# Plain float32 on two column halves for the output projection and the MLP of a hybrid decoder layer

## The chip, the cores and the metric

One Trainium2 chip, all 8 cores. Each core computes 64 of the 512 sequence rows of the layer's output and reads all weights from HBM itself. The metric is the device time in microseconds of the slowest core. Engines: PE is TensorE (matmul), with PEld its weight loads; DVE is VectorE, ACT ScalarE, POOL GpSimd, SP SyncE, whose queue issues nearly all transfers.

## The reference

All arrays are float32: x is 1 x 512 x 1024, w_in 1024 x 2560, w_out 1024 x 1024, w_mlp_up 1024 x 4096, w_mlp_down 4096 x 1024.

```python
u = rms_norm(h, norm1_g[l])
z = u @ w_in[l]
q, k, v, xl, gl = jnp.split(z, splits, axis=-1)
...                      # rope on q, k
attn = dilated_attention(q, k, v).reshape(B, S, ATTN_WIDTH)
lru = rg_lru_branch(xl, gl, ...)
mixed = jnp.concatenate([rms_norm(attn, attn_out_g[l]),
                         rms_norm(lru, lru_out_g[l])], axis=-1)
h = h + mixed @ w_out[l]
u = rms_norm(h, norm2_g[l])
f = jnp.square(jax.nn.relu(u @ w_mlp_up[l]))
h = h + f @ w_mlp_down[l]
return rms_norm(h, final_g)
```

## The kernel before

The weights come as a stream of 46 units of 128 x 2048 float32 (1 MB each), in the order of use: 10 for the input projection (K, Q, GL, XL, V, two each), 4 for the output projection (UNIT_OUT = 10), 32 for the MLP (UNIT_MLP = 14). SP's queue issues them in that order (load_unit, L228); each waits until its place in SBUF, a "raw" slot (raw_slot, L52), is free.

Nearly all products are float32 in two parts. ACT copies a unit to w_hi in the rounded type fp32r (split_hi, L666), DVE subtracts it from the unit into w_lo (split_lo, L906); four pairs w_hi, w_lo take turns. The raw slot is free again when w_lo is done. Activations are held in the same way: mix, u2 and f have 2 x 64 columns, the hi parts of the core's 64 rows and then their lo parts. So one matmul with 128 columns of weights loaded into PE gives both parts, in the upper and the lower 64 partitions of PSUM, and each block of 128 weight rows needs two matmuls, one against w_hi and one against w_lo (own_passes, L356). The two halves of PSUM are added later: through the matrix sel, which has two stacked identities, or at the end by a copy and an addition.

The MLP runs in 8 panels of 512 hidden columns. up(j) multiplies u2 by 8 blocks of w_mlp_up into one bank; ACT scales it into z_rows; turn_up(j) (via turn_own, L462) turns it with sel in four small matmuls, put in the middle of up(j + 1); ACT applies relu and square; DVE writes the lo part of f. down(j) multiplies 4 blocks of f by both 512-column ranges of w_mlp_down and accumulates in two banks over all panels. The order is up 0, up 1, up 2, down 0, up 3, down 1, and so on to up 7, down 5, down 6, down 7 (PANELS). Before down(0) carry_h (L564) puts h into the accumulators; before down(6) spread_row (L365) spreads the final gain over partitions. keep_warm (L588) runs matmuls on ones.

The output projection (output, L507) does the four blocks of the recurrence's half and then those of attention. After it PE turns x and z (turn_x, turn_z), sums the row halves (L540), and begins up(0); the row norm of h (DVE L1133, ACT L844, POOL L339, L289, L285: rstd2) is needed only where ACT evacuates up(0) (L855). After the last down come the addition of halves (DVE L1153, L1156), the final norm and the store.

On each engine the program order is the order written in its block; ACT and DVE have the splits of units placed between their other work, by hand ahead of the MLP and by the PANELS loops in it. unit_used, step_done, up_done and down_done say when PE has finished with a unit (wait_unit_released, L208).

Of the kernel before, what the change touches and what calls it, by code (L numbers as in the profile page):

```python
# [19 lines left out]
P = 128  # L20
COLS = 512
# [13 lines left out]
RAW_OWN, RAW_KEYS, RAW_COLUMNS, RAW_ROWS, RAW_SLOTS = 3, 4, 5, 9, 11  # L35
# [31 lines left out]
def unit_parts(n):  # L67

    return 2 if n >= UNITS - 3 else 1
# [10 lines left out]
def layer_kernel(nc, x_rows, x_own, w_stream, params_in, gate_w_in, norm1_g, final_g,  # L80
# [5 lines left out]
    with ctx:  # L86
# [7 lines left out]
        w_hi = [sb(f"w_hi{s}", [P, UNIT], f32r) for s in range(SLOTS)]  # L94
        w_lo = [sb(f"w_lo{s}", [P, UNIT], f32r) for s in range(SLOTS)]
# [22 lines left out]
        def place(name, width, *tenants):  # L118

            given = []  # L120
            for group in tenants:
# [18 lines left out]
        xs, normed, raw_rows0, raw_rows1, gate_r, gate_i, decay_a, mix, branch_sq, u2, h, y_out, z_rows, relu, f_full, h_gained = place(  # L140
# [4 lines left out]
            [("mix", [P, KB, 2 * OWN], f32r), ("branch_sq", [P, KB, 2, OWN])],  # L145
            [("u2", [P, KB, 2 * OWN], f32r), ("h", [P, D_MODEL]), ("y_out", [P, D_MODEL]), ("z_rows", [P, 2, COLS]),
             ("relu", [P, 2, 4 * OWN]), ("f_full", [P, 2, 4 * OWN]), ("h_gained", [P, KB, OWN])])
# [3 lines left out]
            [("f", [P, D_FF // P, 2 * OWN], f32r)])  # L151
# [3 lines left out]
        raw += [raw_own, raw_keys, *raw_columns, raw_rows0, raw_rows1]  # L155

# [36 lines left out]
        lru_hi, att_hi, lru_ready, att_ready = sem("lru_hi"), sem("att_hi"), sem("lru_ready"), sem("att_ready")  # L193
        out_done, att_scaled, out_evac = sem("out_done"), sem("att_scaled"), sem("out_evac")
        h_summed, h_ready, h_sq_done, rstd2_ready = sem("h_summed"), sem("h_ready"), sem("h_sq_done"), sem("rstd2_ready")
        h_turned, h_gain_done, u2_hi_done, u2_ready = sem("h_turned"), sem("h_gain_done"), sem("u2_hi_done"), sem("u2_ready")
        up_done, z_evac, sel_done, relu_done = sem("up_done"), sem("z_evac"), sem("sel_done"), sem("relu_done")
        f_hi_done, squared, f_ready, down_done = sem("f_hi_done"), sem("squared"), sem("f_ready"), sem("down_done")
# [25 lines left out]
        def _(sp):  # L224
# [3 lines left out]
            def load_unit(n):  # L228
                before = raw_previous(n)
                if before is not None:  # L230
                    sp.wait_ge(lo_done, 2 * (before + 1))
                elif raw_slot(n) == RAW_OWN:
                    sp.wait_ge(step_done, STEP_GL + 1)
                elif raw_slot(n) == RAW_KEYS:
                    sp.wait_ge(scores_done, PAIRS)
                elif RAW_COLUMNS <= raw_slot(n) < RAW_ROWS:

                    sp.wait_ge(step_done, STEP_V + raw_slot(n) - RAW_COLUMNS)
                elif raw_slot(n) >= RAW_ROWS:
                    sp.wait_ge(row_normed, TILES)  # L240
# [109 lines left out]
        def _(pe):  # L350
# [10 lines left out]

            def wait_unit(n, halves=2):
                pe.wait_ge(lo_done, 2 * n + halves)

# [177 lines left out]
            def up(j, i):  # L542
                b = bank(UP_BANKS[j % 2])
                if j >= 2:
                    pe.wait_ge(z_evac, j - 1)
                for kb in range(KB):
                    n, k = UNIT_MLP + 2 * i + kb // 4, kb % 4
                    if k == 0:
                        wait_unit(n)
                    last = own_passes(b, u2[:, kb, :], n, slice(k * COLS, (k + 1) * COLS), kb == 0, kb == KB - 1)  # L550
# [13 lines left out]
            def carry_h():  # L564

                pe.wait_ge(h_ready, 2)
                for hf in range(2):
                    pe.matmul(bank(DOWN_BANKS[hf]), ident[0:OWN, :], h[0:OWN, hf * COLS:(hf + 1) * COLS], start=True, stop=False)  # L568

            def down(j, i):  # L570
# [3 lines left out]
                for q in range(4):  # L574
                    kb = 4 * j + q
                    n, k = UNIT_MLP + 2 * i + q // 2, q % 2
                    if unit_parts(n) == 2:
                        wait_unit(n, 1 + k)
                    elif k == 0:
                        wait_unit(n)  # L580
# [77 lines left out]
        def _(act):  # L658
# [7 lines left out]
            def split_hi(n, halves=1, which=(0, 1)):  # L666
# [4 lines left out]
                for e in which[:halves]:  # L671
                    if n == UNITS - 1 and e:
                        act.wait_ge(last_half_in, 16)
# [106 lines left out]
            split_hi(10)  # L780
# [4 lines left out]
            split_hi(11)  # L785
# [20 lines left out]
            def branch_hi(first_kb, par, done):  # L806
                for c in range(CB):
                    act.activation(mix[:, first_kb + c, 0:OWN], branch[:, first_kb + c, :], ACT.Copy,
                                   scale=params[:, par + c:par + c + 1]).then_inc(done, 1)

            split_hi(12)
# [4 lines left out]
            branch_hi(CB, PAR_LRU_G, lru_hi)  # L816
# [6 lines left out]
            branch_hi(0, PAR_ATT_G, att_hi)  # L823
            branch_square(0, att_sq_done)
            split_hi(13)
            split_hi(14)
            split_hi(15, 2)
            split_hi(16, 2, (0,))

# [5 lines left out]
            split_hi(16, 2, (1,))  # L835
            for hf in range(2):
                act.wait_ge(h_gain_done, hf + 1)
                act.activation(u2[:, 4 * hf:4 * hf + 4, 0:OWN], h_gained[:, 4 * hf:4 * hf + 4, :], ACT.Copy).then_inc(u2_hi_done, 1)
            split_hi(17)
# [17 lines left out]
            def activate(j):  # L857
# [4 lines left out]
                act.activation(f[:, 4 * j:4 * j + 4, 0:OWN], relu[:, j % 2, :].rearrange("p (k s) -> p k s", s=OWN),  # L862
                               ACT.Square).then_inc(f_hi_done, 1)
                if j >= 2:
                    act.wait_ge(f_ready, j - 1)
                act.activation(f_full[:, j % 2, :], relu[:, j % 2, :], ACT.Square).then_inc(squared, 1)


            evacuated = 0
            for i, (kind, j) in enumerate(PANELS):  # L870
                if kind == "down" and j == FF_PANELS - LAG:
                    activate(FF_PANELS - 1)
                for n in (UNIT_MLP + 2 * (i + 1), UNIT_MLP + 2 * (i + 1) + 1):
                    if UNIT_MLP + 3 < n < UNITS:
                        split_hi(n, unit_parts(n))
                    if i and PANELS[i - 1][0] == "up" and evacuated == PANELS[i - 1][1]:
                        evacuate_up(evacuated)
                        evacuated += 1
                if kind == "up" and j >= 1:
                    activate(j - 1)  # L880
# [16 lines left out]
        def _(dve):  # L897
# [128 lines left out]
            def branch_lo(first_kb, par, hi, done):  # L1026
                for c in range(CB):
                    dve.wait_ge(hi, c + 1)
                    dve.scalar_tensor_tensor(mix[:, first_kb + c, OWN:2 * OWN], branch[:, first_kb + c, :], params[:, par + c:par + c + 1],
                                             mix[:, first_kb + c, 0:OWN].bitcast(f32), ALU.mult, ALU.subtract).then_inc(done, 1)  # L1030

# [46 lines left out]
            split_lo(10)  # L1078
# [4 lines left out]
            split_lo(11)  # L1083
# [7 lines left out]
            branch_lo(CB, PAR_LRU_G, lru_hi, lru_ready)  # L1091
# [3 lines left out]
            dve.wait_ge(att_evac, 2)  # L1095
            branch_lo(0, PAR_ATT_G, att_hi, att_ready)
            split_lo(12)
            branch_mean(0, LRU, lru_summed, lru_mean)
            split_lo(13)
# [152 lines left out]
```

## Time and profile before

| | us |
|---|---|
| Median of 3 runs (211.13 to 214.66) | 212.94 |
| Span of the profiled execution, slowest core | 210.3 |
| Spans of the 8 cores in it | 206.8 to 210.3 |
| PE busy in it | 189.4 |
| DVE busy | 163.2 |
| ACT busy | 147.0 |
| POOL busy | 39.9 |
| HBM read | 52.59 MB, 251 GB/s over the span |

The span goes from the first to the last instruction of the core; the measured time of an execution also holds what lies around it. Busy time counts instructions in execution; matmuls are pipelined, so the spacing of their starts, not their length, says how fast they go. Plain float32 matmuls appear as two instructions each. A granted clock of 1.00 is TensorE at 2.4 GHz, 0.50 at 1.2 GHz; between them it is a mean over the stretch.

### The profile page before, as it was taken

What the parts mean: (1) busy time and instruction counts of PE and PEld (TensorE: products, weight loads), DVE (VectorE), ACT (ScalarE), POOL (GpSimd) and SP (SyncE); (2) the same over time, 40 slices, a digit from 0 to 9 for tenths busy, and PEclk for the clock granted to TensorE, in tenths of its full rate; (3) what the DMA queues carried; (4) which work ended last, traced back from release to release, by engine and by line L of the source; (5) the groups of instructions that cost most, each with busy time, mean ns of one, the idle gap of its engine ahead of it and who ended that gap; (6) DMA issues with size and microseconds to landing.
All of it is one profiled execution on the core that took longest, in us unless ns stands there. A gap on an engine that the chain in (4) does not pass through costs nothing. (4 is left out here: it accounts for less than half of the span.)

```text
span 210.3 us, 2424 instructions; the slowest of 8 cores (206.8 to 210.3 us)
## 1 busy us (share of the span) xinstructions
PE 189.4 (90%) x878; PEld 150.4 (72%) x878; DVE 163.2 (78%) x174; ACT 147.0 (70%) x177; POOL 39.9 (19%) x52
## 2 busy tenths in 40 slices
PE   8299999989999999999799993999999999999930
PEld 8298888868776767888688873768886868776720
DVE  0138697789978959969895693879899999999560
ACT  2258886775163687985886474898899999997231
POOL 1102829998200000000042044000000000000001
PEclk9859999999999999999979996699999999998896
DMA  5999999999240546859959939999999999996002
GB/s 144 238 348 342 338 313 307 321 343 343 92 171 30 203 159 240 234 204 327 304 182 314 277 87 290 335 305 295 324 321 344 352 346 343 352 336 227 0 0 51
DMA packets 8414, 53.01 MB, mean 252 GB/s; under 512 B 1105, under 2 KB 1233, under 8 KB 2642
## 3 DMA queue, kind: packets, MB, share of 16 engines
q1 hardware_dynamic: 7794, 51.65, 75.1%
q0 software_dynamic: 320, 1.05, 1.7%
q10 hardware_dynamic: 288, 0.16, 0.3%
q8 instruction: 7, 0.11, 0.2%
q14 instruction: 5, 0.04, 0.1%
HBM read 52.59 MB, written 0.26 MB: 251 GB/s over the span
## 5 line engine op out<-in xcount | busy, mean ns | idle before, releaser
L912 DVE TENSOR_TENSOR w_lo<-raw,w_hi 128x2048 fp32r<-128x2048 f32 (+1 forms) x53 | 104.6, 2006 | 11.8 <-ACT w_hi L675 11.6
L675 ACT ACTIVATE w_hi<-raw 128x2048 fp32r<-128x2048 f32 (+1 forms) x53 | 87.6, 1681 | 7.1 <-PE ps L360 2.3
L359 PE MATMUL ps<-w_hi,u 128*128 128x512 f32 x64 | 27.5, 429 | 1.5 <-DVE w_lo L912 1.5
L359 PE MATMUL ps<-w_hi,f 128*128 128x512 f32 x64 | 26.8, 418 | 0.0
L360 PE MATMUL ps<-w_lo,f 128*128 128x512 f32 x64 | 26.1, 408 | 0.0
L360 PE MATMUL ps<-w_lo,u 128*128 128x512 f32 x64 | 26.1, 408 | 0.0
L352 PE MATMUL ps<-w_hi,u 128*128 128x512 f32 x48 | 20.0, 416 | 0.0
L339 POOL TENSOR_TENSOR sum_sq<-sum_sq 128x1 f32<-128x1 f32 (+1 forms) x2 | 2.5, 1258 | 87.7 <-ACT z_att L889 76.2
L354 PE MATMUL ps<-w_hi,u 128*128 128x512 f32 x48 | 18.9, 393 | 0.0
L353 PE MATMUL ps<-w_lo,u 128*128 128x512 f32 x48 | 18.7, 390 | 0.0
L285 POOL TENSOR_TENSOR rstd<-mean_sq,minus_half 128x1 f32<-128x1 f32 (+1 forms) x8 | 8.2, 1027 | 54.7 <-DVE mean_sq L1023 54.2
L359 PEld LDWEIGHTS ps<-w_hi,u 128*128 128x128 f32 x64 | 12.8, 199 | 6.1 <-issue 3.0
L359 PEld LDWEIGHTS ps<-w_hi,f 128*128 128x128 f32 x64 | 12.6, 197 | 5.7 <-issue 1.6
L360 PEld LDWEIGHTS ps<-w_lo,f 128*128 128x128 f32 x64 | 12.6, 197 | 2.7
L360 PEld LDWEIGHTS ps<-w_lo,u 128*128 128x128 f32 x64 | 12.7, 199 | 2.4
L352 PE MATMUL ps<-u,w_hi 128*128 128x512 f32 x32 | 13.3, 415 | 0.6 <-DVE w_lo L912 0.6
L591 PE MATMUL ps<-ones 128*128 128x128 f32 x74 | 12.3, 340 | 1.0 <-POOL ones L280 1.0
L354 PE MATMUL ps<-u,w_lo 128*128 128x512 f32 x32 | 12.7, 395 | 0.0
L353 PE MATMUL ps<-u,w_hi 128*128 128x512 f32 x32 | 12.6, 395 | 0.0
L591 PEld LDWEIGHTS ps<-ones 128*128 128x128 f32 x74 | 11.9, 255 | 1.0 <-POOL ones L280 1.0
L920 DVE SCALAR_TENSOR_TENSOR normed<-xs,rstd,gain 128x1024 f32<-128x1024 f32 x4 | 5.1, 1278 | 9.6 <-DMA gain<-norm_g_dram 9.6
L305 POOL TENSOR_SCALAR hidden<-mask,params 128x512 f32<-128x512 f32 x4 | 11.7, 2945 | 3.8 <-DMA mask<-pad_mask_dram 3.8
(149 smaller groups left out, 308.2 us busy)
## 6 DMA issues: line engine op xcount, KB each, us to landing
raw<-w_stream_dram SPq DMA_DIRECT2D x45, 1024.0 KB, 9.5
xs<-x_rows_dram SPq DMA_DIRECT2D x4, 512.0 KB, 13.1
raw<-w_stream_dram SPq DMA_DIRECT2D x2, 512.0 KB, 16.2
gain<-norm_g_dram SPq DMA_DIRECT2D x1, 512.0 KB, 8.4
gate_w<-gate_w_dram POOLq DMA_DIRECT2D x1, 512.0 KB, 6.7
xo<-x_own_dram SPq DMA_DIRECT2D x1, 512.0 KB, 6.6
mask<-pad_mask_dram POOLq DMA_DIRECT2D x1, 256.0 KB, 6.1
out_rows_dram<-y_out SPq DMA_DIRECT2D x2, 128.0 KB, 2.4
```

Of the source, the lines that this page charges most:

```text
L285: pool.tensor_tensor(rstd[0:rows, col:col + 1], mean_sq[0:rows, col:col + 1], minus_half[0:rows, :], ALU.pow)\
L305: pool.tensor_scalar(hidden[:, c, :], mask[:, :], params[:, PAR_CONV_B + c:PAR_CONV_B + c + 1], None, ALU.mult)\
L339: then(pool.tensor_tensor(sum_sq[0:rows, col:col + 1], sum_sq[0:rows, col:col + 1], sum_sq[0:rows, col + 1:col + 2], ALU.add))
L352: pe.matmul(dst, a_hi, b_hi, start=first, stop=False)
L353: pe.matmul(dst, a_hi, b_lo, start=False, stop=False)
L354: return pe.matmul(dst, a_lo, b_hi, start=False, stop=last)
L359: pe.matmul(dst, act, w_hi[s][:, cols], start=first, stop=False)
L360: return pe.matmul(dst, act, w_lo[s][:, cols], start=False, stop=last)
L591: pe.matmul(bank(b, P), ones[:, :], ones[:, :], start=True, stop=True)
L675: act.activation(w_hi[n % SLOTS][:, part], raw[raw_slot(n)][:, part], ACT.Copy).then_inc(hi_done, 2 // halves)
L912: dve.tensor_tensor(w_lo[s][:, part], raw[raw_slot(n)][:, part], w_hi[s][:, part].bitcast(f32), ALU.subtract)\
L920: dve.scalar_tensor_tensor(normed[:, n % 2, :], xs[:, t, :], rstd[:, t:t + 1], gain[:, :], ALU.mult, ALU.mult)\
```

## The change

The output projection and the MLP use the raw units directly, as plain float32. mix, u2 and f hold the 64 rows once, unsplit. Even blocks of 128 rows of weights go to PE's upper column half and PSUM partitions 0 to 63, odd blocks to the lower half and partitions 64 to 127 (own_half). The two halves are added where hi and lo were added before. The splits of units 10 to 45 go from ACT and DVE, as do the lo parts of mix, u2 and f. The space of the four w_hi, w_lo pairs becomes eight more raw slots once units 6 to 9 are done, so there are 19; from unit 12 on a slot is free when PE has finished with the unit in it.

```diff
-    return (0, 1, 5, 4, 6, 2, 7, 3, 8)[(n - UNIT_V - 4) % 9]
+    if n < UNIT_OUT + 4:
+        return n - UNIT_OUT - 2
+    return (15, 16, 17, 18, 4, 5, 6, 7, 8, 11, 12, 13, 14, 2, 3, 0, 1)[(n - UNIT_OUT - 4) % 17]
...
             def load_unit(n):
                 before = raw_previous(n)
-                if before is not None:
+                if before is not None and before < UNIT_OUT:
                     sp.wait_ge(lo_done, 2 * (before + 1))
+                elif before is not None:
+                    wait_unit_released(sp, before)
...
+                elif raw_slot(n) >= RAW_HALVES:
+                    last_split = UNIT_XL + 2 if raw_slot(n) < RAW_HALVES + 4 else UNIT_XL
+                    wait_unit_released(sp, last_split + (raw_slot(n) - RAW_HALVES) // 2 % 2)
...
+            def own_half(b, e, act, n, cols, first, last):
+
+                return pe.matmul(bank(b)[e * OWN:(e + 1) * OWN, :], act, raw[raw_slot(n)][:, cols], start=first, stop=last)
...
+            def wait_raw(n):
+                pe.wait_ge(raw_in[raw_slot(n)], 16 * (raw_uses(n) + 1))
...
                     for hf in range(2):
-                        last = own_passes(bank(into[hf]), mix[:, kb, :], n, slice((2 * k + hf) * COLS, (2 * k + hf + 1) * COLS),
-                                          i == 0, i == CB - 1)
+                        last = own_half(into[hf], i % 2, mix[:, kb, :], n, slice((2 * k + hf) * COLS, (2 * k + hf + 1) * COLS),
+                                        i < 2, i >= CB - 2)
...
-                        wait_unit(n)
-                    last = own_passes(b, u2[:, kb, :], n, slice(k * COLS, (k + 1) * COLS), kb == 0, kb == KB - 1)
+                        wait_raw(n)
+                    last = own_half(UP_BANKS[j % 2], kb % 2, u2[:, kb, :], n, slice(k * COLS, (k + 1) * COLS), kb < 2, kb >= KB - 2)
...
                 for hf in range(2):
-                    pe.matmul(bank(DOWN_BANKS[hf]), ident[0:OWN, :], h[0:OWN, hf * COLS:(hf + 1) * COLS], start=True, stop=False)
+                    pe.matmul(bank(DOWN_BANKS[hf])[0:OWN, :], ident[0:OWN, 0:OWN], h[0:OWN, hf * COLS:(hf + 1) * COLS], start=True, stop=False)
...
                     for hf in range(2):
-                        last = own_passes(bank(DOWN_BANKS[hf]), f[:, kb, :], n, slice((2 * k + hf) * COLS, (2 * k + hf + 1) * COLS),
-                                          False, kb == D_FF // P - 1)
+                        last = own_half(DOWN_BANKS[hf], kb % 2, f[:, kb, :], n, slice((2 * k + hf) * COLS, (2 * k + hf + 1) * COLS),
+                                        kb == 1, kb >= D_FF // P - 2)
...
-            evacuated = 0
-            for i, (kind, j) in enumerate(PANELS):
-                if kind == "down" and j == FF_PANELS - LAG:
-                    activate(FF_PANELS - 1)
-                for n in (UNIT_MLP + 2 * (i + 1), UNIT_MLP + 2 * (i + 1) + 1):
-                    if UNIT_MLP + 3 < n < UNITS:
-                        split_hi(n, unit_parts(n))
...
+            for j in range(FF_PANELS):
+                evacuate_up(j)
+                activate(j)
```

## Rows read from the trace of the kernel before

**Rows 1.** The page: busy us (share of the span) and instructions of each engine
```profile
PE 189.4 (90%) x878; PEld 150.4 (72%) x878; DVE 163.2 (78%) x174; ACT 147.0 (70%) x177; POOL 39.9 (19%) x52
```

**Rows 2.** By stage: span, PE, PEld, DVE, ACT, POOL busy, clock, DMA, GB/s; costliest groups
```profile
60.00:80.00 20.00, 20.00 (x77) 14.35 (x77) 16.76 (x30) 12.92 (x21) 0.00 (x0) 1.00 0.46 167
...
140.00:160.00 20.00, 20.00 (x92) 15.51 (x90) 18.32 (x10) 18.61 (x18) 0.00 (x0) 1.00 1.00 316
160.00:180.00 20.00, 19.00 (x88) 14.67 (x87) 20.00 (x13) 19.69 (x18) 0.00 (x0) 1.00 1.00 346
...
L912 DVE TENSOR_TENSOR w_lo<-raw,w_hi 128x2048 fp32r<-128x2048 f32 (+1 forms) x53 | 104.6, 2006 | 11.8 <-ACT w_hi L675 11.6
L675 ACT ACTIVATE w_hi<-raw 128x2048 fp32r<-128x2048 f32 (+1 forms) x53 | 87.6, 1681 | 7.1 <-PE ps L360 2.3
```

**Rows 3.** The chain that ended last, in the MLP: start us, us, what
```profile
160.63 2.21 DVE w_lo L912
...
165.08 0.85 PE ps L465 x8
```

**Rows 4.** Timeline in up(0): start us, us, engine, line; two-part products
```profile
120.80 0.40 PE L359 MATMUL ps<-w_hi,u 128*128 128x512 f32 x1
...
121.27 0.40 PE L359 MATMUL ps<-w_hi,u 128*128 128x512 f32 x1
```

**Rows 5.** Timeline and instructions of plain float32 matmuls, the last two of 64 columns
```profile
56.80 1.02 PE L451 MATMUL ps<-hidden,gate_w 128*128 128x512 f32 x2
57.65 1.02 PE L452 MATMUL ps<-hidden,gate_w 128*128 128x512 f32 x2
58.51 0.60 PE L459 MATMUL ps<-consts,k_rows 128*128 128x128 f32 x4
...
190.67 1.93 PE L368 MATMUL ps<-gain_row,ones 1*64 1x512 f32 x4
...
L368 PEld LDWEIGHTS ps<-gain_row,ones x4: 127/132/132, 190.7 to 191.6; 1*64 1x64 f32 x4
```

**Rows 6.** Timeline of the output projection, and its first part in the table by stage
```profile
102.94 0.48 PE L359 MATMUL ps<-w_hi,mix 128*128 128x512 f32 x1
...
108.30 0.95 PE L503 MATMUL ps<-ones,branch_sq 128*128 128x1 f32 x8
109.11 0.48 PE L359 MATMUL ps<-w_hi,mix 128*128 128x512 f32 x1
...
113.02 2.00 PE L527 MATMUL ps<-consts,xo 64*128 64x64 f32 x16
...
103.00:108.30 5.30, 5.30 (x18) 4.17 (x18) 5.27 (x8) 4.57 (x5) 2.17 (x1) 0.68 0.58 206
```

**Rows 7.** Timeline from the row sums to the first turn_up, and the stage behind
```profile
118.56 1.94 PE L540 MATMUL ps<-z_rows,consts 128*128 128x512 f32 x4
...
120.15 0.58 PE L359 MATMUL ps<-w_hi,u 128*128 128x512 f32 x1
...
121.15 1.28 DVE L1133 TENSOR_TENSOR h<-ps,xo 128x512 f32<-128x512 f32 x2
...
128.73 0.69 ACT L855 ACTIVATE z_rows<-ps,rstd 128x512 f32<-128x512 f32 x1 [3.50 <-issue]
...
129.47 1.97 PE L465 MATMUL ps<-consts,z_rows 128*128 128x64 f32 x8 [3.40 <-ACT z_rows L855]
...
130.00:135.00 5.00, 5.00 (x16) 4.23 (x16) 3.11 (x3) 4.13 (x6) 0.00 (x0) 0.51 0.99 342
```

**Rows 8.** Timeline of SP's queue: the first units issued behind xo
```profile
98.01 10.60 SPq L242 DMA_DIRECT2D raw<-w_stream_dram  x3
```

**Rows 9.** The last stages, and PE's last instruction with DVE behind it
```profile
190.00:195.00 5.00, 5.00 (x18) 3.00 (x18) 4.97 (x6) 4.19 (x7) 0.00 (x0) 0.80 0.51 192
195.00:200.00 5.00, 5.00 (x20) 3.99 (x19) 2.52 (x3) 0.70 (x1) 0.00 (x0) 0.86 0.00 0
...
201.84 0.69 DVE L1153 COPY z_rows<-ps 64x512 f32<-64x512 f32 x1 [4.31 <-PE ps L360]
```

More of the change, by code:

```diff
@@ L91, in sem @@
             return ctx.enter_context(nc.semaphore(name))
-        w_hi = [sb(f"w_hi{s}", [P, UNIT], f32r) for s in range(SLOTS)]
-        w_lo = [sb(f"w_lo{s}", [P, UNIT], f32r) for s in range(SLOTS)]
         raw = [sb(f"raw{s}", [P, UNIT]) for s in range(RAW_OWN)]
@@ L138, in layer_kernel @@
         u_own, raw_own = place("own_columns", UNIT, [("u_own", [P, KB, 2 * OWN], f32r)], [(f"raw{RAW_OWN}", [P, UNIT])])
-        xs, normed, raw_rows0, raw_rows1, gate_r, gate_i, decay_a, mix, branch_sq, u2, h, y_out, z_rows, relu, f_full, h_gained = place(
+        xs, normed, raw_rows0, raw_rows1, gate_r, gate_i, decay_a, mix, branch_sq, u2, h, y_out, z_rows, relu = place(
             "recurrence", 3 * CB * SEQ,
@@ L144, in layer_kernel @@
             [("gate_r", [P, CB, SEQ]), ("gate_i", [P, CB, SEQ]), ("decay_a", [P, CB, SEQ])],
-            [("mix", [P, KB, 2 * OWN], f32r), ("branch_sq", [P, KB, 2, OWN])],
-            [("u2", [P, KB, 2 * OWN], f32r), ("h", [P, D_MODEL]), ("y_out", [P, D_MODEL]), ("z_rows", [P, 2, COLS]),
-             ("relu", [P, 2, 4 * OWN]), ("f_full", [P, 2, 4 * OWN]), ("h_gained", [P, KB, OWN])])
+            [("mix", [P, KB, OWN]), ("branch_sq", [P, KB, 2, OWN])],
+            [("u2", [P, KB, OWN]), ("h", [P, D_MODEL]), ("y_out", [P, D_MODEL]), ("z_rows", [P, 2, COLS]),
+             ("relu", [P, 2, 4 * OWN])])
         conv_in, hidden, f = place(
@@ L155, in layer_kernel @@
         raw += [raw_own, raw_keys, *raw_columns, raw_rows0, raw_rows1]
+        w_hi, w_lo = [], []
+        for s in range(SLOTS):
+            hi, lo, raw_hi, raw_lo = place(f"halves{s}", 2 * UNIT, [(f"w_hi{s}", [P, UNIT], f32r), (f"w_lo{s}", [P, UNIT], f32r)],
+                                           [(f"raw{RAW_HALVES + 2 * s}", [P, UNIT]), (f"raw{RAW_HALVES + 2 * s + 1}", [P, UNIT])])
+            w_hi.append(hi)
+            w_lo.append(lo)
+            raw += [raw_hi, raw_lo]
         banks = [ctx.enter_context(nc.psum_tensor(f"ps{n}", [P, 2 * COLS], f32)) for n in range(4)]
@@ L804, in branch_square, with branch_gain @@
                    .then_inc(done, 1)
-            def branch_hi(first_kb, par, done):
+            def branch_gain(first_kb, par, done):
                 for c in range(CB):
-                    act.activation(mix[:, first_kb + c, 0:OWN], branch[:, first_kb + c, :], ACT.Copy,
+                    act.activation(mix[:, first_kb + c, :], branch[:, first_kb + c, :], ACT.Copy,
                                    scale=params[:, par + c:par + c + 1]).then_inc(done, 1)
-            split_hi(12)
             evacuate(STEP_V + 2)
@@ L815, in _ @@
             act.wait_ge(y_done, CB)
-            branch_hi(CB, PAR_LRU_G, lru_hi)
+            branch_gain(CB, PAR_LRU_G, lru_ready)
             branch_square(CB, y_sq_done)
@@ L834, in _ @@
                 act.activation(z_att[:, hf, :], bank(ATT_BANKS[hf]), ACT.Copy, scale=rstd[:, ATT:ATT + 1]).then_inc(att_scaled, 1)
[L835 to L839, printed above, removed]
             for hf in range(2):
@@ L1024, in branch_mean @@
                    .then_inc(done, 1)
[L1026 to L1030, printed above, removed]
             dve.wait_ge(gain_in, 16)
@@ L1108, in _ @@
                    .then_inc(out_evac, 1)
[L1110 to L1112 removed]
+            for hf in range(2):
                 k = slice(4 * hf, 4 * hf + 4)
                 dve.wait_ge(h_turned, hf + 1)
[L1116 removed]
+                dve.tensor_tensor(u2[:, k, :], bank(H_TURN[hf], 4 * OWN).rearrange("p (k s) -> p k s", s=OWN),
                                   params[:, PAR_N2_G + 4 * hf:PAR_N2_G + 4 * hf + 4].unsqueeze(2).to_broadcast([P, 4, OWN]), ALU.mult)\
[L1118 to L1129 removed]
+                   .then_inc(u2_ready, 1)
             for hf in range(2):
@@ L1133, in _ @@
                 dve.tensor_tensor(h[:, cols], bank(H_BANKS[hf]), xo[:, cols], ALU.add).then_inc(h_ready, 1)
-            split_lo(16, 2, (1,))
-            def f_lo(j):
-                dve.wait_ge(squared, j + 1)
-                dve.wait_ge(f_hi_done, j + 1)
-                blocks = slice(4 * j, 4 * j + 4)
-                dve.tensor_tensor(f[:, blocks, OWN:2 * OWN], f_full[:, j % 2, :].rearrange("p (k s) -> p k s", s=OWN),
-                                  f[:, blocks, 0:OWN].bitcast(f32), ALU.subtract).then_inc(f_ready, 1)
-            for i, (kind, j) in enumerate(PANELS):
-                if kind == "down" and j == FF_PANELS - LAG:
-                    f_lo(FF_PANELS - 1)
-                for n in (UNIT_MLP + 2 * (i + 1), UNIT_MLP + 2 * (i + 1) + 1):
-                    if UNIT_MLP + 2 < n < UNITS:
-                        split_lo(n, unit_parts(n))
-                if kind == "up" and j >= 1:
-                    f_lo(j - 1)
             dve.wait_ge(down_done, FF_PANELS)
```

67 lines of the change are left out of this document (13 added, 54 removed).

## The prediction

> **What bounds the kernel now.** I read the page's busy table first. PE, DVE and ACT are busy for 90%, 78% and 70% of the span [rows 1]: three engines near one another, so a share alone decides nothing. The table by stage comes next. From 140 to 180 us, inside the MLP, PE, DVE, ACT and the DMA share all stand near full [rows 2]. DVE and ACT are there for one job: their two costliest groups are the split of a weight unit, ACT writing w_hi (L675) in 1.68 us on the mean and DVE writing w_lo (L912) in 2.01 us, 53 whole or half pieces each for 46 units [rows 2]. The chain of waits then tells which of the three is last. It alternates between w_lo pieces of DVE and PE's products; at 160.63 a w_lo piece of 2.21 us stands in it, then PE's products and a turn_up [rows 3]. So in the middle of the MLP the split is the late one, but only by a little. A check of PE alone: from the first turn_up (129.47 [rows 7]) to PE's end (201.65, 0.2 before DVE's 201.84 [rows 9]) are 72.2 us. PE's own work in it is 14.5 panels of 16 products at 0.232 us [rows 4] = 53.8, eight turn_up at 0.85 [rows 3] = 6.8, carry_h and spread_row at about 1.8 each (four instructions like those of [rows 5]) = 3.6, and 4.4 for stretches at half clock: 4.9 us of half clock in 130 to 135 and 2.0 + 1.4 us in 190 to 200 [rows 7, 9], each costing half its length. Together 68.6, so only 3.6 us of that stage are waits for a split. That is the most that dropping the splits can give back there without a change on PE.
>
> **The change, part by part. The splits.** 36 of the 46 units (4 of the output projection, 32 of the MLP) lose their ACT and DVE pieces, of 104.6 and 87.6 us [rows 2] some 36/46, so 82 us of DVE and 69 us of ACT. This takes away the 3.6 us above. Ahead of the MLP it takes away nothing on the path: PE is full, and up to 97 us nearly so, by its products of the input projection (20.0 of 20 us from 60 to 80 [rows 2]), and the recurrence waits for gates that PE delivers. I cost it at 0 there; its cover is PE's own work. The f_lo, u2_lo and mix pieces (0.4 us and less each) go as well, off the path.
>
> **The products.** This is the part that decides. Before, a block of 128 rows of weights takes two products, w_hi and w_lo, against activations that hold hi and lo halves side by side: two w_hi products 0.47 us apart with a w_lo product between them [rows 4], so 0.232 a product and 0.464 a block. After, it takes one plain float32 product against 64 columns. The trace has plain float32: each is two instructions, and four of 512 columns (L451 twice, L452 twice) run from 56.80 to 58.51, 0.427 us each, 0.853 a product [rows 5]. Half the columns make it no shorter: spread_row has 64 columns, and its four take 1.93 us with the last one's tail [rows 5]. So alone a block costs 0.853 us, nearly twice the 0.464 of before. It comes down to 0.427 only if the products of the even blocks (upper half of PE) and of the odd ones (lower half) stream at the same time. No row of before has two column halves in flight, so the price lies between 0.427 and 0.853 a block.
>
> Which of them depends on order. Call 0.427 us a slot. In every stretch that I read PE starts matmuls strictly in program order, and the next one waits for the one ahead. If it does so with halves too, then in up(), where the halves alternate each product, the order is A1 A2 (upper) B1 B2 (lower): B1 starts with A2, B2 with the next A1, two instructions a slot. In output() and down() both column ranges of a block come first: A1 A2 B1 B2 all upper, then C1 C2 D1 D2 lower. C1 can start with B2, but B1 must wait for A2. Starts are at slots 0, 1, 2, 3, 3, 4, 5, 6, and the next A1 at 6: six slots for eight instructions, where full overlap would have four and none eight. I take this middle case. The Trainium skill, TensorE: Matmul & The Clock Gate, section Part 3 (The mechanism), says the same of packed tiles: matmuls on different tiles overlap but start and end in program order, only weight loads are pulled ahead; a sum by it is the one below. Each time the halves give way to a full-array product one more slot is lost, since the last B2 runs alone.
>
> **The sum in this middle case**, on the profiled execution (span 210.3).
> Output part 0 starts at 102.94 as before (it waits for the sums, whose input comes from the recurrence). 16 instructions take 13 slots, 5.55 us, and the half clock of this stretch (0.68 over 5.3 us, 3.4 us of it [rows 6]) adds 1.7: 7.25 against 5.36 now. Part 1 takes 5.55 against 3.91 (109.11 to 113.02 [rows 6]). up(0) moves from 120.15 by 1.9 + 1.6 = 3.5 to 123.65.
> up(0) and half of up(1) take 13 slots to 129.2; then PE waits for rstd2. That chain gets shorter: h is added at 121.15, behind a split piece, in 1.28 us; the two sums of L540 end by 120.5 [rows 7], so with DVE free the second addition ends near 121.2 and not 122.4. Its end, z_rows at 128.73 [rows 7], comes at 128.73 + 3.5 - 1.3 = 130.9, and turn_up(0) at 129.47 + 2.2 = 131.65.
> What is left: 6.5 up panels (52 slots), 8 down panels of two six-slot rounds (96), 9 breaks: 157 slots = 67.0; turn_up 6.8; carry_h 1.7; spread_row 1.9; half clock 4.4 as before. Together 81.8, so PE ends at 213.45, 11.8 later than 201.65. The tail behind it does not change. 210.3 + 11.8 = 222.1; the median of the runs, 212.94, lies 2.6 above the span, hence **about 225 us**, 5.6% slower.
> Two unseen prices beside it. A weight load of 64 columns lasts 0.13 us [rows 5]; if at each crossing to the other half it cannot begin before the matmul ahead starts, that is 0.13 at 64 crossings in up and 32 in down, 12.5 us more (237). At nothing it hides under a 0.427 slot; I take nothing, as loads lie under the matmul ahead in the rows of now. And a change between halves and full array may cost nothing (turn_up follows w products now without a gap) or the tail of one matmul, 0.59 less 0.43, twice at each of nine breaks: 3 us. I take nothing. On this last the Trainium skill, TensorEngine Tiling (Array Packing), section Key Properties, says that a change of tiling mode drains TensorE; by it the sum would be near 228.
>
> **The transfers.** The new slots let units wait in the space of the old halves. SP holds at xo's wait as now: the unit behind xo is issued at 98.01 [rows 8], and 26 units and xo follow. Before, these 27.8 MB took till about 192.5 (half a share in 190 to 195 [rows 9]). Now 13 MLP units (to the one in slot 14) need no release by the MLP at all, so the queue never runs dry. At 316 to 346 GB/s [rows 2] it takes 80 to 88 us and ends by 178 to 186. PE asks for the last unit later than that in every case here. Cost 0; this cover goes when PE ends before 186.
>
> **The rivals.**
> (a) *Full overlap*: a busy half does not hold up the other one's instructions (a short queue for each half). Then output is 9 slots each, +0.2 us in all; turn_up(0) at 129.47 + 0.2 - 1.3 = 128.4; 52 + 64 + 9 = 125 slots = 53.4, and 10.4 + 4.4 more: PE ends at 196.6, 5.05 earlier. 205.2 + 2.6 = **208 us**, faster by 2.4%. It decides from down() alone: at four slots a round it holds, at five (+13.7/2 us there) the gain is gone. For it speaks that matmuls of now follow without a gap, so that the next one is ready at the array's edge; against it that nothing shows two queues.
> (b) *No overlap at all*, the change not doing what it says: float32 blocks at 0.853. Output +3.1 and +2.9; up(0) at 126.15; up(0) and half of up(1) run 24 slots to 136.4, past rstd2, so no stall. Then 232 slots = 99.1, 10.4, and 1.7 of half clock: 247.6, 46 later, **259 us**. For it: every float32 product here, whatever its width, takes 0.853. Against it: the two halves share neither columns nor PSUM partitions. The Trainium skill, TensorE: Matmul & The Clock Gate, Part 3 (Measured speedup vs the span model), has three column tiles at 2.38 times the pace of one; no row here shows it.
> (c) *The transfers become the bound*: would need PE to end before 186, and would give 186 + 8.7 (PE's end to the span's now) + 2.6 = 197. PE's work even in (a) is too long; I give it 3%.
>
> **How the numbers follow.** Middle case 0.44, (a) 0.33, (b) 0.18, (c) and the rest 0.05. The forecast is the middle case's 225, its own range 219 (no slot lost at breaks, 3.8 us, and half the half clock, 2.2) to 238 (the crossings, 12.5). With (a) the range is 205 to 240, which leaves out (b) and (c). About 2% is what a measurement of this kernel tells from no change. Faster by more: (c), and rather more than half of (a), 0.24. Within: the rest of (a), 0.14. Slower: middle and (b), 0.62.
>
> **What would show it.** Starts in down(): six, four or eight slots of 0.427 a round of two blocks; in up() one slot for two instructions, with an upper and a lower one starting together. up(0) near 123.65, PE's end at 213 (196.6 in (a), 247.6 in (b)). No w_hi or w_lo behind unit 9; DVE and ACT below half busy in the MLP. The last weight transfer landed by 186. An overlap that differs by the order of instructions would be seen as up fast and down slow; if both are alike, the order argument is wrong. If PE waits on raw tiles, the transfers are costed wrong.

## The result and the profile after

The changed kernel takes 202.35 us (median of 5 runs) against 212.94: the ratio is 0.952, 95% interval 0.944 to 0.959. In three later sets it was 0.945 (0.938 to 0.952), 0.949 (0.943 to 0.955) and 0.949 (0.944 to 0.955). The forecast was 225 us, slower; its range began at 205. The direction was wrong. In some executions the cores of one die show a lower clock and the time is some per cent longer: the ratios and their intervals, and the medians of the experiments below, leave those out.

The page of the profile after, of its slowest core (7): span, busy time of each engine, slices of clock and DMA, the two groups of plain float32 products, and the chain by line.

```profile
span 200.2 us, 2237 instructions; the slowest of 8 cores (194.2 to 200.2 us)
PE 183.0 (91%) x878; PEld 117.0 (58%) x878; DVE 77.8 (39%) x115; ACT 78.7 (39%) x126; POOL 32.9 (16%) x52
PEclk9959999999999999999996999999999999998896
DMA  4999999999606239996079999999999999994002
PE ps L372 34%; DMA raw<-w_stream_dram 15%; PE ps L480 5%; PE ps L360 4%; PE ps L362 4%; PE ps L361 4%; DVE hidden L973 2%; DVE w_lo L898 2%; ACT w_hi L687 2%; PE ps L467 2%; PE ps L466 2%; SPq L229 1%; DVE gate_i L972 1%; PE ps L490 1%; PE ps L518 1%
L372 PE MATMUL ps<-raw,f 128*64 128x512 f32 x128 | 30.8, 625 | 0.0
L372 PE MATMUL ps<-raw,u 128*64 128x512 f32 x128 | 30.3, 598 | 0.0
```

DVE fell from 163.2 to 77.8 us and ACT from 147.0 to 78.7, about what was forecast [rows 1]. PE is busy for nearly as long as before, 183.0 us against 189.4, and is now alone in the chain from the output projection to its own last product. The 256 products' instructions of the MLP have records of 0.6 us, but together they occupy 61 us of PE: two run at a time.

The slowest core of the profile before is core 1, that of the profile after is core 7, so I compare core 1 with itself (span 210.3, then 195.4). Its timeline after, at the places of [rows 6, 7, 9]: start, length, engine, line.

```profile
102.62 3.70 PE L372 MATMUL ps<-raw,mix 128*64 128x512 f32 x16
106.26 1.05 PE L518 MATMUL ps<-ones,branch_sq 128*128 128x1 f32 x8
107.24 3.70 PE L372 MATMUL ps<-raw,mix 128*64 128x512 f32 x16
110.87 2.00 PE L542 MATMUL ps<-consts,xo 64*128 64x64 f32 x16
...
116.42 1.94 PE L555 MATMUL ps<-z_rows,consts 128*128 128x512 f32 x4
...
118.39 0.69 DVE L1091 TENSOR_TENSOR h<-ps,xo 128x512 f32<-128x512 f32 x1 [0.17 <-PE ps L555]
...
119.92 0.19 POOL L347 TENSOR_TENSOR sum_sq<-sum_sq 128x1 f32<-128x1 f32 x1 [11.78 <-ACT z_att L843]
120.20 0.19 POOL L297 TENSOR_SCALAR mean_sq<-sum_sq 128x1 f32<-128x1 f32 x1
120.48 0.55 POOL L293 TENSOR_TENSOR rstd<-mean_sq,minus_half 128x1 f32<-128x1 f32 x1
121.99 0.69 ACT L854 ACTIVATE z_rows<-ps,rstd 128x512 f32<-128x512 f32 x1 [2.15 <-PE ps L372]
123.59 0.66 PE L480 MATMUL ps<-consts,z_rows 128*128 128x64 f32 x4
```

| Core 1 | before | after | difference |
|---|---|---|---|
| up to the start of output part 0 | 102.94 | 102.62 | -0.3 |
| from there to the row sums (L540, L555) | 15.6 | 13.8 | -1.8 |
| row sums to the first turn_up | 10.9 | 7.2 | -3.7 |
| first turn_up to PE's end | 72.2 | 63.6 | -8.6 |
| tail, rest of the span | 8.65 | 8.2 | -0.4 |

PE's end, 187.16, is just ahead of where DVE starts, 187.18. In the fourth row, the pieces of PE's work after, against the prediction's sum for before, add up like this: products 51.5 us against 53.8 (a block of weights costs 0.427 us in place of 0.464), turn_up 8.3 against 6.8, carry_h and spread_row 3.7 against 3.6, no half clock against some 4.4, and no wait against 3.6.

Core 1 gained 14.9 us, the measured time only 10.6. Core 1 had more half clock before than the other cores (granted clock 0.943 over its span, the others 0.953 to 0.973), and after it was spared two stretches of it that cost 1.7 us each: one in output part 0 that cores 4, 6 and 7 have, one behind spread_row that cores 2, 4, 5 and 7 have. Core 7, the slowest after, has both. So some 3 us of core 1's 14.9 are luck of this core in this execution.

In the third row the three POOL instructions took 0.19, 0.19 and 0.55 us; before they had taken 2.33, 2.11 and 0.55 us, as the profile of before has them:

```profile
123.48 2.33 POOL L339 TENSOR_TENSOR sum_sq<-sum_sq 128x1 f32<-128x1 f32 x1 [11.42 <-ACT z_att L844]
...
125.91 2.11 POOL L289 TENSOR_SCALAR mean_sq<-sum_sq 128x1 f32<-128x1 f32 x1
...
128.10 0.55 POOL L285 TENSOR_TENSOR rstd<-mean_sq,minus_half 128x1 f32<-128x1 f32 x1
```

The chain of core 1 in the MLP (start, length, what) shows the pace of the products. A stretch of 32 instructions lies between two turn_up: half an up panel, a down panel, half an up panel.

```profile
124.69 3.58 PE ps L372 x16
128.27 1.04 PE ps L480 x8
...
139.42 7.07 PE ps L372 x32
146.49 1.03 PE ps L480 x8
147.52 7.07 PE ps L372 x32
...
180.07 7.08 PE ps L372 x32
...
187.18 0.70 DVE z_rows L1094
```

7.07 us for 32 instructions is 0.221 us each. Sixteen slots of 0.427 are 6.83, so all of it but 0.24 us is full overlap, in down() as in up(). On each of the eight cores the four stretches of 32 between 138 and 180 us take 7.07 us.

### The profile page after: what moved, and what is told of

It reads as the page before. It is cut to its first block, busy times and chain, and to the rows that moved or that the text cites. A ratio compares the mean times of both kernels' runs of the same rounds, so it can differ in the third digit from the quotient of the medians.

```text
span 200.2 us, 2237 instructions; the slowest of 8 cores (194.2 to 200.2 us)
## 1 busy us (share of the span) xinstructions
PE 183.0 (91%) x878; PEld 117.0 (58%) x878; DVE 77.8 (39%) x115; ACT 78.7 (39%) x126; POOL 32.9 (16%) x52
## 4 chain that ended last, share of the span: by engine, by line
PE 63%; DMA 15%; DVE 9%; ACT 7%; SPq 2%; issue 2%; POOLq 0%; POOL 0%; DVEq 0%; ACTq 0%
PE ps L372 34%; DMA raw<-w_stream_dram 15%; PE ps L480 5%; PE ps L360 4%; PE ps L362 4%; PE ps L361 4%; DVE hidden L973 2%; DVE w_lo L898 2%; ACT w_hi L687 2%; PE ps L467 2%; PE ps L466 2%; SPq L229 1%; DVE gate_i L972 1%; PE ps L490 1%; PE ps L518 1%
## 5 line engine op out<-in xcount | busy, mean ns | idle before, releaser
L372 PE MATMUL ps<-raw,f 128*64 128x512 f32 x128 | 30.8, 625 | 0.0
L372 PE MATMUL ps<-raw,u 128*64 128x512 f32 x128 | 30.3, 598 | 0.0
L898 DVE TENSOR_TENSOR w_lo<-raw,w_hi 128x2048 fp32r<-128x2048 f32 (+1 forms) x12 | 23.1, 1933 | 6.2 <-ACT w_hi L687 6.2
L372 PEld LDWEIGHTS ps<-raw,f 128*64 128x64 f32 x128 | 11.4, 142 | 18.4 <-issue 18.4
L687 ACT ACTIVATE w_hi<-raw 128x2048 fp32r<-128x2048 f32 (+1 forms) x12 | 19.4, 1626 | 4.0 <-DMA raw<-w_stream_dram 2.1
L360 PE MATMUL ps<-w_hi,u 128*128 128x512 f32 x48 | 19.9, 414 | 0.0
L362 PE MATMUL ps<-w_hi,u 128*128 128x512 f32 x48 | 18.8, 391 | 0.0
L361 PE MATMUL ps<-w_lo,u 128*128 128x512 f32 x48 | 18.7, 389 | 0.0
L372 PEld LDWEIGHTS ps<-raw,u 128*64 128x64 f32 x128 | 9.5, 136 | 13.9 <-issue 13.5
L362 PE MATMUL ps<-u,w_lo 128*128 128x512 f32 x32 | 12.5, 391 | 0.0
L361 PE MATMUL ps<-u,w_hi 128*128 128x512 f32 x32 | 12.5, 390 | 0.0
L951 DVE SCALAR_TENSOR_TENSOR hidden<-conv_in,params,hidden 128x512 f32<-128x512 f32 x16 | 12.0, 751 | 0.5
L480 PEld LDWEIGHTS ps<-consts,z_rows 128*128 128x128 f32 x64 | 7.7, 191 | 6.5 <-issue 6.5
## 6 DMA issues: line engine op xcount, KB each, us to landing
out_rows_dram<-y_out SPq DMA_DIRECT2D x2, 128.0 KB, 2.3
```

Source lines behind the costliest of these rows:

```text
L360: pe.matmul(dst, a_hi, b_hi, start=first, stop=False)
L361: pe.matmul(dst, a_hi, b_lo, start=False, stop=False)
L362: return pe.matmul(dst, a_lo, b_hi, start=False, stop=last)
L372: return pe.matmul(bank(b)[e * OWN:(e + 1) * OWN, :], act, raw[raw_slot(n)][:, cols], start=first, stop=last)
L480: last = pe.matmul(bank(b)[:, p * OWN:(p + 1) * OWN], src[:, p * P:(p + 1) * P], sel[:, 0:OWN], start=True, stop=True)
L687: act.activation(w_hi[n % SLOTS][:, part], raw[raw_slot(n)][:, part], ACT.Copy).then_inc(hi_done, 2 // halves)
```

## The experiments

The kernels ran in three sets of four, each set on one chip, with the changed kernel unaltered in each.

### How far the halves run apart

The forecast rested on program order. If PE really waited in order, down() would lose two slots a round, and it lost none. Either PE starts instructions of one half past waiting ones of the other, or a 64-column float32 instruction is as quick as 0.214 us by itself. Three kernels change only which half a product goes to. First, halves that change every two blocks in down():

```diff
-                        last = own_half(DOWN_BANKS[hf], kb % 2, f[:, kb, :], n, slice((2 * k + hf) * COLS, (2 * k + hf + 1) * COLS),
-                                        kb == 1, kb >= D_FF // P - 2)
+                        last = own_half(DOWN_BANKS[hf], kb // 2 % 2, f[:, kb, :], n, slice((2 * k + hf) * COLS, (2 * k + hf + 1) * COLS),
+                                        kb == 2, kb in (29, 31))
```

> In down() the halves change every two blocks, so eight upper instructions stand ahead of eight lower ones (four and four in the changed kernel). Theory Q, each half takes its own instructions and runs well ahead of the other: nothing changes, a down panel of 16 stays at 3.4 us and the time at 202 us. Rival S, a short look-ahead of about the four instructions seen so far: 2 to 4 slots of 0.427 more in each of 8 panels, 7 to 14 us, so 209 to 216 us. Strict order with no look-ahead would give 6 slots more a panel, 20 us.

It took 212.7 us (one execution) against 200.9 for the changed kernel on that chip, 11.8 more, inside what rival S expected. The chain of its core 3:

```profile
142.83 8.78 PE ps L372 x32
151.61 1.04 PE ps L480 x8
152.65 8.78 PE ps L372 x32
```

A stretch takes 8.78 us, less 0.24 that is 20.0 slots in place of 16. So there is a look-ahead, and it is short: counted like the prediction's rounds, strict order would be 23 slots here and 21 in the changed kernel. The timeline of core 0 shows products of the following up panel (u) starting ahead of older ones of down (f):

```profile
155.62 1.51 PE L372 MATMUL ps<-raw,f 128*64 128x512 f32 x5
156.54 0.64 PE L372 MATMUL ps<-raw,u 128*64 128x512 f32 x1
156.96 0.59 PE L372 MATMUL ps<-raw,f 128*64 128x512 f32 x1
157.02 0.59 PE L372 MATMUL ps<-raw,u 128*64 128x512 f32 x1
157.39 0.59 PE L372 MATMUL ps<-raw,f 128*64 128x512 f32 x1
...
157.82 0.59 PE L372 MATMUL ps<-raw,f 128*64 128x512 f32 x1
```

When the first of u starts, at 156.54, three older ones of f have yet to start: those at 156.96, 157.39 and 157.82.

Second, almost everything to the upper half:

```diff
-                        last = own_half(into[hf], i % 2, mix[:, kb, :], n, slice((2 * k + hf) * COLS, (2 * k + hf + 1) * COLS),
+                        last = own_half(into[hf], int(i == 0), mix[:, kb, :], n, slice((2 * k + hf) * COLS, (2 * k + hf + 1) * COLS),
-                                        i < 2, i >= CB - 2)
+                                        i < 2, i in (0, CB - 1))
...
-                    last = own_half(UP_BANKS[j % 2], kb % 2, u2[:, kb, :], n, slice(k * COLS, (k + 1) * COLS), kb < 2, kb >= KB - 2)
+                    last = own_half(UP_BANKS[j % 2], int(kb == 0), u2[:, kb, :], n, slice(k * COLS, (k + 1) * COLS), kb < 2, kb in (0, KB - 1))
...
-                        last = own_half(DOWN_BANKS[hf], kb % 2, f[:, kb, :], n, slice((2 * k + hf) * COLS, (2 * k + hf + 1) * COLS),
+                        last = own_half(DOWN_BANKS[hf], int(kb == 0), f[:, kb, :], n, slice((2 * k + hf) * COLS, (2 * k + hf + 1) * COLS),
-                                        kb == 1, kb >= D_FF // P - 2)
+                                        kb == 0, kb in (0, D_FF // P - 1))
```

> Only block 0 of each up panel, block 0 of all down panels and block 0 of each output part go to the lower half; all else goes to the upper. Theory Q, the gain is the overlap of two halves, each serial in itself at 0.427 us an instruction: up takes 14 slots in place of 8, down 16 in place of 8, output 12 in place of 8, together some 116 slots, 49.5 us more, about 252 us. Rival T, a float32 instruction of 64 columns is simply as quick as 0.214 us whichever half it is on: 202 us.

It took 248.6 us (one execution), 47.7 more than 200.9 where theory Q had 49.5. A stretch of 32 in its chain (core 1):

```profile
155.13 13.02 PE ps L372 x32
168.15 1.03 PE ps L480 x8
```

13.02 us, less the same 0.24, are 30 slots, the number of instructions that go to the upper half. So one half alone takes 0.427 us an instruction as in [rows 5], and the overlap is what makes plain float32 worth having here.

Counting with the rule "a half may start its next instruction while up to three older ones of the other half still wait" gives 16 slots for the changed kernel's stretch, 20 for runs of eight, and 18 for an order that had not run yet:

```diff
-                        last = own_half(DOWN_BANKS[hf], kb % 2, f[:, kb, :], n, slice((2 * k + hf) * COLS, (2 * k + hf + 1) * COLS),
-                                        kb == 1, kb >= D_FF // P - 2)
+                        last = own_half(DOWN_BANKS[hf], (0, 0, 0, 1, 1, 1, 0, 1)[2 * q + hf], f[:, kb, :], n, slice((2 * k + hf) * COLS, (2 * k + hf + 1) * COLS),
+                                        kb == (2, 1)[hf], (kb, hf) in ((31, 0), (28, 1), (30, 0), (31, 1)))
```

> The blocks' column ranges of a down panel are dealt so that six upper instructions are followed by six lower, two upper and two lower. Theory W3, a half may start an instruction while up to three older ones of the other half still wait (this gives 16 slots for runs of four and 20 for runs of eight in the stretch of 32 between two turn_up, as measured): 18 slots for this order, 7.9 us a stretch in place of 7.07, and about 6 us more in all, 207 to 209 us. With a reach of five or more the stretch stays at 7.07 and the time at 202; with strict order it would be 21 slots, 9.2 us a stretch.

The chain (core 7):

```profile
142.95 7.93 PE ps L372 x32
```

7.93 us, the 18 slots and 0.24 to the hundredth, and so on all eight cores (7.92 or 7.93); 207.6 us (one execution), inside the expected 207 to 209, on a chip where the changed kernel took 201.9. The number three comes from counting, not from a look at the queue: one order forecast ahead, two explained, and the starts at 156.54 to 157.82 above bear it out. A reach of two would make 19 slots of this order and 21 of the runs of eight, a reach of four 17 and 19.

### Why rstd2 came early: DVE keeps POOL waiting

The splits that went had run on DVE at the same time as POOL's instructions. One kernel puts DVE work back there in the changed kernel (its result is not used; `spare` is a new tensor for it), the other takes it away in the kernel before.

```diff
...
                 dve.tensor_tensor(h[:, cols], bank(H_BANKS[hf]), xo[:, cols], ALU.add).then_inc(h_ready, 1)
+            for _ in range(3):
+                then(dve.tensor_tensor(spare[:, :, :], hidden[:, :, :], hidden[:, :, :], ALU.subtract))
```

> Three DVE subtractions of 128 x 2048 (like a w_lo piece, SBUF to SBUF, result unused) stand right behind the addition of h, at the time when POOL works out rstd2. Theory P, POOL's small instructions are slow in the kernel before because DVE's splits keep it off: POOL's three go from 0.19, 0.19 and 0.55 us back to about 2.3, 2.1 and 0.55, rstd2 comes 4 us later, turn_up(0) 2 us later (its slack is about 2), with some half clock behind it: 204 to 207 us. Rival: POOL's times have another cause and nothing changes: 202 us.

The timeline of its slowest core (7):

```profile
121.02 6.93 DVE L1093 TENSOR_TENSOR spare<-hidden 128x2048 f32<-128x2048 f32 x3
...
121.94 1.42 POOL L347 TENSOR_TENSOR sum_sq<-sum_sq 128x1 f32<-128x1 f32 x1 [11.78 <-ACT z_att L843]
...
123.45 2.23 POOL L297 TENSOR_SCALAR mean_sq<-sum_sq 128x1 f32<-128x1 f32 x1
...
125.76 2.60 POOL L293 TENSOR_TENSOR rstd<-mean_sq,minus_half 128x1 f32<-128x1 f32 x1
128.44 0.69 ACT L854 ACTIVATE z_rows<-ps,rstd 128x512 f32<-128x512 f32 x1 [6.58 <-issue]
129.18 1.12 PE L480 MATMUL ps<-consts,z_rows 128*128 128x64 f32 x8 [3.51 <-ACT z_rows L854]
```

The stage behind it in the table by stage, same core:

```profile
130.00:135.00 5.00, 5.00 (x19) 1.58 (x18) 0.00 (x0) 1.49 (x3) 0.00 (x0) 0.66 1.03 338
```

The three POOL instructions now last 1.42, 2.23 and 2.60 us (the third was expected to stay at 0.55), and each ends about where a DVE piece of 2.3 us does, at 123.3, 125.6 and 128.0: the first two within 0.1 us, the third 0.4 behind. PE stands for 3.51 us before the first turn_up, and behind it the granted clock is 0.66. The kernel took 206.7 us, 5.8 more than the changed one beside it (ratio to before 0.972, 0.966 to 0.978). That is half of the gain of 11.65 us on this chip, the half clock behind the wait included.

> The changed kernel, unaltered, beside the others on this chip: 202 us, ratio 0.952 to the kernel before; both theories expect the same.

This is that partner: 200.93 us.

```diff
             split_lo(16, 2, (1,))
+            dve.wait_ge(rstd2_ready, 1)
```

> The kernel before, with one wait added: DVE holds its next splits, behind the second half of unit 16, until rstd2 is there. Theory P, DVE's splits keep POOL off: POOL's three small instructions fall from 2.33, 2.11 and 0.55 us to 0.19, 0.19 and 0.55, DVE loses 1.1 us by the hold, turn_up(0) comes 2 to 3.5 us earlier (129.5 to 126 or 127.5), the half clock behind it shrinks, and the kernel takes 208 to 211 us in place of 212.7, unless the later splits or transfers take the gain back. Rival: POOL's times have another cause; the hold only costs, 213 to 214 us.

The timeline of its slowest core (6):

```profile
123.50 0.20 POOL L339 TENSOR_TENSOR sum_sq<-sum_sq 128x1 f32<-128x1 f32 x1 [11.12 <-ACT z_att L844]
123.79 0.20 POOL L289 TENSOR_SCALAR mean_sq<-sum_sq 128x1 f32<-128x1 f32 x1
124.07 0.55 POOL L285 TENSOR_TENSOR rstd<-mean_sq,minus_half 128x1 f32<-128x1 f32 x1
...
125.92 1.05 PE L465 MATMUL ps<-consts,z_rows 128*128 128x64 f32 x8
```

The longest piece of its chain:

```profile
161.87 19.91 DMA raw<-w_stream_dram
```

One added wait shortens two POOL instructions from 2.3 and 2.1 to 0.2 us, and the first turn_up comes at 125.9 where on before's slowest core it came at 129.5. Yet the kernel gains little: 210.7 against 212.2 us, ratio 0.995 (0.991 to 0.999). The rest is given back later: 19.9 us of the chain in one piece are weight transfers, and all eight cores have such a piece (18.7 to 20.6 us). The chain of core 1 before has none; there it went over w_lo pieces and PE [rows 3]. But two of the other cores of before, 2 and 7, have one, so that kernel already stood close to the transfers. That of core 2:

```profile
166.70 16.56 DMA raw<-w_stream_dram
```

The Trainium skill, SBUF — State Buffer, section Who interferes with whom, says that DVE and GpSimd share a pair of SBUF ports under an exclusive lock, and that a DVE instruction with two SBUF inputs contends with a GpSimd instruction that reads SBUF, the later one waiting until the other ends. The traces agree: 0.19 us with DVE idle, 2.33 us beside w_lo pieces of 2.3 us in the kernel before, up to 2.60 us beside the added subtractions. That it is the ports and not something else that the two engines share, no run here shows apart.

### What the new slots do

```diff
-    if n < UNIT_OUT + 4:
-        return n - UNIT_OUT - 2
-    return (15, 16, 17, 18, 4, 5, 6, 7, 8, 11, 12, 13, 14, 2, 3, 0, 1)[(n - UNIT_OUT - 4) % 17]
+    return (0, 1, 5, 4, 6, 2, 7, 3, 8)[(n - UNIT_V - 4) % 9]
```

> The changed kernel with the nine slots of before and their order; a slot is still free when PE has finished with it. Theory D, the eight slots in the place of the halves carry part of the gain since otherwise the transfers become the bound: unit 17 can be issued only at about 103 us, and 29 units and xo from there at 3.05 us each end near 193, PE two us later in place of 187: 208 to 211 us. Rival: PE stays the bound and the slots were not needed, 201 us.

It took 223.1 us, ratio 1.052 (1.044 to 1.060): 12 us beyond what the theory had. Its chain, slowest core:

```profile
108.07 13.38 DMA xo<-x_own_dram
...
174.03 25.48 DMA raw<-w_stream_dram
```

Two costs stand in it. xo is issued behind units 17 to 19, which now wait for the output projection, and turn_x needs it. Then transfers bound the MLP. To part them, xo goes behind unit 16:

```diff
-                if n == UNIT_MLP + 5:
+                if n == UNIT_MLP + 2:
```

> As the nine-slot kernel, but xo is issued behind unit 16 and so ahead of the units that wait for the output projection. Theory X, of the 23 us that nine slots cost, some 10 to 13 were PE's wait for xo and the rest the transfers as the bound (units from 17 on start at about 103 us, 88 us of transfer): 209 to 214 us. Rival: xo's place makes little difference, the transfers alone give 222 to 225.

215.2 us, ratio 1.008 (1.004 to 1.011), a little above the expected 209 to 214. So xo's place was worth some 9 us (1.052 against 1.008, two chips), and with nine slots the transfers alone take back all that the products and rstd2 give. Its chain in the MLP has 44 us of them in two pieces:

```profile
143.98 18.02 DMA raw<-w_stream_dram
...
164.10 26.43 DMA raw<-w_stream_dram
```

### Two stretches at half clock

In three of eight cores of the first profile after (the expectation of the next run says four), output part 0 took 5.4 us and not 3.7, behind a stand of 1.5 us, and on core 7 a stretch of the end, behind turn_up(7) and spread_row, ran at 0.55. Its last piece of products took 8.78 us for it, where core 1 needed 7.08. First, seven matmuls on ones fill the stand:

```diff
+            keep_warm(5, 7)
             branch_sums(CB, 0, y_sq_done, lru_summed)
             output(0)
```

> The changed kernel with seven keep_warm matmuls (1.5 us) in the place where PE waits ahead of the first branch sums. In four of eight cores output part 0 ran partly at half clock after that wait (5.4 us in place of 3.7). Theory W, filling the wait keeps the clock: 0.5 to 1.7 us less on the slowest core, 199.5 to 200.5 us. Rival: the clock falls for other stretches, or the matmuls delay the sums: 201 to 202 us.

199.8 us, ratio 0.941 (0.935 to 0.947), against 201.0 and 0.949 (0.943 to 0.955) for its partner: inside what theory W expected, though the two intervals overlap. The traces say more than the times: in none of its eight cores was part 0 long (4.6 us from sums to sums, 6.3 in four of the partner's). Over all profiles here, part 0 was long on 14 of 32 cores of the changed kernel and on none of 16 with the seven matmuls.

> The changed kernel again, as the partner of the last two on this chip: 201 to 202 us, ratio 0.945 to 0.952.

Then spread_row moves between down(6) and down(7) too:

```diff
...
                         turn_up(FF_PANELS - 1)
-
+                    if j == FF_PANELS - 1:
                         pe.wait_ge(final_gain_in, 16)
                         spread_row(FINAL_GAIN_BANKS, OWN).then_inc(final_gain_spread, 1)
```

> The seven keep_warm matmuls as before, and spread_row put between down(6) and down(7) in place of right behind turn_up(7), so that the two stretches of little activity (1.0 and 1.9 us) stand apart. Theory H, the half clock at 184 to 187 us follows on them together: without it 1.5 us less, 198 to 199 us. Rival: the clock falls all the same or elsewhere: 200 us as with keep_warm alone.

199.9 us, ratio 0.938 (0.934 to 0.943), against 201.9 and 0.949 (0.944 to 0.955) for its partner: the lowest ratio here, and both edits together are worth about 1%. Theory H had 198 to 199 us, its rival 200. The end's stages (span, PE, PEld, DVE, ACT, POOL, clock, DMA, GB/s), core 7 of the changed kernel first, then core 6 of this one:

```profile
184.00:187.00 3.00, 3.00 (x12) 0.90 (x10) 0.00 (x0) 0.00 (x0) 0.00 (x0) 0.55 0.00 0
```

```profile
184.00:187.00 3.00, 3.00 (x12) 0.91 (x11) 0.00 (x0) 0.00 (x0) 0.00 (x0) 1.00 0.14 57
```

The last products behind spread_row were long (8.6 to 8.8 us in place of 7.1) on 24 of the 32 cores of the changed kernel and on four of eight with keep_warm alone; with spread_row moved the clock from 176 to 188 us is 1.00 on all eight. So the half clock is gone there. What that adds in time to keep_warm alone (0.938 against 0.941) lies inside the intervals, and stays open.

> The changed kernel again, as the partner of the last: 201 to 202 us, ratio 0.945 to 0.952.

## Why the prediction was wrong

**The bound of before.** Right in what it named, and short: it had 3.6 us of waits for splits in the MLP, and counted the slow rstd2 chain and the 4.4 us of half clock as given. The rows that it names for the half clock, 4.9 and 3.4 us at half cost, make 4.15 and not 4.4; the turn_up ahead of them [rows 7], 1.97 us in place of 0.85, was at half clock too, so 4.4 is near all the same. After the change no wait for a split is left, as forecast.

**The removed splits.** 82 and 69 us were forecast to leave DVE and ACT; 85 and 68 left. "Ahead of the MLP it takes away nothing on the path" held: part 0 started 0.3 us earlier.

**The order of products: the step that failed.** "B1 must wait for A2 ... I take this middle case", six slots a round. The records of before show matmuls starting in program order, but in none of them do products on two different halves follow one another, so they say nothing of two halves. A round of down takes four slots, where the sum had six; the runs of six and eight show that a half passes three waiting instructions of the other. The order argument as such was sound and only its reach wrong: at runs of eight it costs 11.8 us. The rule of the Trainium skill that the prediction cites for it (TensorE: Matmul & The Clock Gate, Part 3, The mechanism), that matmuls on different tiles start in program order, does not hold for these halves: a product of u starts at 156.54, older ones of f at 156.96 and later. This step alone parts 225 from rival (a)'s 208, to which I gave 0.33, and it made the direction wrong; the rest, from 208 to 202, lies mainly in the rstd2 chain and the half clock, which follow below.

**The price of a slot** was right: 0.427 us, and 30 of them for the lopsided stretch. A break costs 0.16 to 0.24 us in place of a slot (51.5 us of products less 116 slots are 2.0 for nine), 1.9 us less in all, and the 3 us more for tails at them did not come; the crossings, bounded by 12.5 us, cost nothing. turn_up takes 1.03 us, not 0.85, 1.5 us more over eight.

**The rstd2 chain: mis-sized.** The forecast moved its start by 1.3 us and left its length. Its start did move: POOL began 4.9 us after L540's start before (123.48 less 118.56) and 3.5 after. But its length fell from 5.2 us (123.48 to 128.65) to 1.1 (119.92 to 121.03), and that term was costed at nothing. Its two slow instructions were waits for DVE, whose splits the change takes away. On core 1 the first turn_up no longer waits for it at all: z_rows waits for up(0) itself. With that the half clock behind it is gone as well: the granted clock is 1.00 from 120 to 140 on all eight cores, where [rows 7] had 0.51 from 130 to 135. "half clock 4.4 as before" was wrong by 2.5 us there; the end's share comes and goes between cores.

**Rival (a)** named the mechanism, halves that do not hold each other up, but its 208 us lacked the same terms. By its own sum PE would end at 196.6; on core 1 it ended at 187.16. Its turn_up(0) was forecast at 128.4 and came at 123.6: 0.3 us from the earlier start, 2.0 from the output stage (1.7 of them half clock, which core 1 did not have there this time) and 2.4 from rstd2. Behind it 68.2 us were forecast and 63.6 measured; nearly all of the difference is the 4.4 of half clock, which this core had nowhere. About 3 us of all this are luck of core 1, as said above, and the slowest core, 7, spans 200.2 us where (a) had 205.2.

**Rival (b)** is excluded by the 7.07 us stretches. **Rival (c)** and the transfers: right for the changed kernel. DMA was forecast to end by 178 to 186; on core 1 its share is 0.63 from 180 to 183 and 0.01 from 183 on, with PE ending at 187. The transfers end some 4 us ahead of PE, and the new slots are what pays for it: with nine this cover is gone and so is the gain.

## What to carry to other kernels

Work with 64 columns of weights on each side can use both column halves of PE at once, and plain float32 then costs a little less per block (0.427 us) than a two-part product (0.464), without the splits. Alternate the halves at least every four instructions: runs of four lost nothing, runs of six and eight did. When an engine's bulk work is removed, look at the small instructions that ran beside it, above all POOL's beside DVE's, as their lengths in the trace hold waits. A gain on one engine is kept only if the next bound lies far enough back: here the same change without more weight slots lost 0.8%, or 5.2% with xo in its old place, and the early rstd2 without the faster rest gained 0.5%.

## What was not expected of the hardware

PE's two column halves took instructions out of program order, past up to three waiting ones (16, 18 and 20 slots for runs of four, six and eight; 21, 21 and 23 in strict order). POOL instructions on 128 x 1 elements last 0.19 us, or as long as the DVE piece beside them, up to 2.6 us. The switches from full array to halves and back cost no more than 0.16 to 0.24 us together around a stretch, the lag of the second half included.
